# Modulation pieces dealt out by a table, another ScalarE order at the embedding's gate, and low parts of shifted rows in one VectorE and one more ScalarE operation

## What was changed

Four things are edited.

1. *Modulation pieces.* A table `ADA_AT` names the pieces of each step of each block. FFN1 takes pieces 0 to 14: one a step, but two in steps 2, 4, 6 and 8. FFN2 takes 15 to 31: none before step 0, one in step 0, two in steps 1 to 8, none in the last. FFN3 takes 32 to 35 in its steps 0 to 3. SyncE issues each piece's DMA in the iteration whose weights the step converts. The first fold holds blocks 0 to 2 and stands at FFN1's end, with the first gate's halving (so POOL's first gate row is written and read back from there); the second fold, blocks 3 to 7, stays at FFN2's end; the third, block 8, moves into FFN3's step 6, between its gate and up products, where TensorE waits until VectorE has read it. TensorE's loop over FFN3's steps is cut in two around step 6.
2. *ScalarE at the embedding's gate.* The cast of chunk `PGATE + 5` leaves its place before the fourth Sigmoid and goes between the fourth and fifth slice of `row_hi`. The third pair of squares and the first `gain_bias` come ahead of the table load. VectorE makes that chunk's low part between the same slices.
3. *Low parts of shifted rows.* For rows 3, 4 and 5 ScalarE follows each high part by a second operation, which reads the high part back and subtracts the shift into the spare buffer; VectorE then needs one operation for each slice, gain times row minus that. ScalarE's second operation waits for the end of its first.
4. *Shifts.* `gains` also writes the negated shifts (`shift2`, 8 columns) for ScalarE's bias.

TensorE around the fold of block 8, before: the end of its loop over FFN3's steps, the last step's gate and up products (128x512 with `whi`, 128x256 with `wlo`), the fold (32x8) and the first down product.

The diff, cut to its core:

```diff
-ADA_FROM = [0, FSTEP, 32, ADA_PIECES]
-MOD_AT = [0, 2 * KT, 8 * KT, 9 * KT]
+ADA_AT = [{-1: [0], 0: [1], 1: [2], 2: [3, 4], 3: [5], 4: [6, 7], 5: [8], 6: [9, 10], 7: [11], 8: [12, 13], 9: [14]},
...
+FOLD_AT = 6
...
@@ SyncE, ffn
                 for i in range(FSTEP - 1):
+                    pieces = ADA_AT[f].get(i - 1, []) if i else []
                     load(b + 2, cols(b + 2, w1, 256 * i + 256), i)
                     load(b + 3, cols(b + 3, w3, 256 * i + 256), i)
-                    if f == 1 and i:
-                        ada(ADA_FROM[1] + 2 * i)
+                    if len(pieces) > 1:
+                        ada(pieces[0])
                     load(b + 4, rows2(b + 4, w2, 256 * i), i)
...
+                    if pieces:
+                        ada(pieces[-1])
...
                 if j == 0:
-                    ada(FSTEP - 1)
-            ada(ADA_FROM[1])
-            ada(ADA_FROM[1] + 1)
+                    ada(ADA_AT[0][9][0])
...
@@ ScalarE
-            def row_hi(m, gain, shift):
+            def row_hi(m, gain, shift, back=None):
 
                 for k in range(KT):
                     act.wait_ge(sem("h_turned"), 4 * (m - 1) + k // 2 + 1)
                     a_.activation(hh[:, k, :], h_of[m][:, k, :], ACT.Identity, bias=shift(k), scale=gain(k)).then_inc(sem("hhi_ready"), 1)
+                    if m == 3 and k == 3:
+                        hi(PGATE + 5)
+                    if back:
+                        act.wait_ge(sem("hhi_ready"), KT * (m - 1) + k + 1)
+                        a_.activation((nb2 if m == 3 else nb)[:, k, :], hh[:, k, :].bitcast(F32), ACT.Identity, bias=back(k)).then_inc(sem("h_rest"), 1)
...
-            for n in range(3):
+            for n in range(4):
                 gate_sig(n)
                 if n:
-                    row_square(3, 0, n - 1)
-                    gain_square(0, n - 1)
-            hi(PGATE + 5)
-            gate_sig(3)
+                    row_square(3, (n - 1) // 2, (n - 1) % 2)
+                    gain_square((n - 1) // 2, (n - 1) % 2)
+                if n == 2:
+                    gain_bias(0)
             a_.preload_act_table_set("natural_log_exp_and_others")
-            row_square(3, 1, 0)
-            gain_square(1, 0)
-            gain_bias(0)
             gain_root(0)
...
@@ VectorE
             def gains(s):
 
+                v_.tensor_scalar(shift2[:, 8 * s:8 * s + 8], modT[:, 24 * s:24 * s + 8], -1.0, None, ALU.mult)
...
+                    if back:
+                        dve.wait_ge(sem("h_rest"), KT * (m - 3) + k + 1)
+                    less = (nb2 if m == 3 else nb)[:, k, :] if back else hh[:, k, :].bitcast(F32)
+                    v_.scalar_tensor_tensor(hl[:, k, :], h_of[m][:, k, :], gain(k), less, ALU.mult, ALU.subtract).then_inc(sem("hlo_ready"), 1)
+                    if m == 3 and k == 3:
+                        lo(PGATE + 5)
...
             def step(f, b, i):
 
                 last = i == FSTEP - 2
+                if f == 2 and i == FOLD_AT:
+                    modulation(3, psX[:, 3, :], 64, 72)
+                    half_gate(64)
...
                     if n == 2 and f == 0:
-                        modulation(1, psX[:, 0, :], 0, 16)
+                        modulation(1, psX[:, 0, :], 0, 24)
+                        half_gate(16)
                         gains(0)
...
@@ TensorE, ffn
-                    if f == 1 and isinstance(i, int) and i == 0:
-                        ada_fold(3, psA[:, 3, :], 16, 24)
+                    if f == 2 and isinstance(i, int) and i == FOLD_AT:
+                        pe.wait_ge(sem("actf_ready"), FSTEP * f + i + 1)
+                        ada_fold(9, psX[:, 3, :], 64, 72)
+                        pe.wait_ge(sem("mod_set"), 3)
                     pe.wait_ge(sem("actf_ready"), FSTEP * f + i + 1)
                     gemm_wide(b + 3, UP, i)
```

More of the change, by code:

```diff
@@ L834, in _ @@
             gain_root(1)
[L835 removed]
+            row_hi(3, lambda k: gain2[:, k:k + 1], lambda k: modT[:, k:k + 1], lambda k: shift2[:, k:k + 1])
             for t in range(TT):
@@ L1056, in row_scale, with row_lo @@
                         v_.tensor_scalar(nbr[:, t, side(c)], xr[:, t, side(c)], st(rs_at + t), None, ALU.mult).then_inc(sem("h_scaled"), 1)
[L1058 to L1060 removed]
+            def row_lo(m, gain, back=False):
+                for k in range(KT):
                     dve.wait_ge(sem("hhi_ready"), KT * (m - 1) + k + 2 - k % 2)
[L1062 to L1078 removed]
+                    if back:
[4 more added lines that the diff above has]
+                        lo(PGATE + 5)
             v_.memset(ones128[:, :], 1.0 / P)
@@ L1465, in step @@
                     conv(f, b + 2, i, 1)
-                if f == 1 and i == 0:
-                    modulation(2, psA[:, 3, :], 16, 24)
-                    half_gate(16)
                 lo(b + 5, i)
@@ L1500, in ffn @@
                     step(f, b, i)
-                if f == 2:
-                    modulation(4, psX[:, 0, :], 64, 72)
-                    half_gate(64)
-                else:
+                if f < 2:
                     lo(b + 33)
@@ L2204, in ffn @@
                 gate_up(0)
-                if f == 1:
-                    pe.wait_ge(sem("mod_set"), 2)
                 down(b + 4, 0, f, True)
-                with pe.Fori(1, FSTEP - 2) as i:
+                if f == 2:
+                    with pe.Fori(1, FOLD_AT) as i:
+                        gate_up(i)
+                        down(b + 4, i, f, False)
+                    gate_up(FOLD_AT)
+                    down(b + 4, FOLD_AT, f, False)
+                with pe.Fori(FOLD_AT + 1 if f == 2 else 1, FSTEP - 2) as i:
                     gate_up(i)
@@ L2248, in _ @@
             ffn(FFN2, 1, 3)
-            pe.wait_ge(sem("mod_set"), 3)
+            pe.wait_ge(sem("mod_set"), 2)
             row_turn(4, 0)
```

62 lines of the change are left out of this document (17 added, 45 removed).

## The program it belongs to

```
cond = jax.nn.silu(c)
mod = (cond @ ada_w[l] + ada_b[l]).reshape(B, N_SUBLAYERS, 3, D_MODEL)
h = modulate(x, norm_g[l, 0], mod[:, 0, 0], mod[:, 0, 1])
x = x + 0.5 * mod[:, 0, 2][:, None, :] * swiglu(h, ffn1_w1[l], ffn1_w3[l], ffn1_w2[l])
h = modulate(x, norm_g[l, 1], mod[:, 1, 0], mod[:, 1, 1])
y = hybrid_mixer(h, ...)
x = x + mod[:, 1, 2][:, None, :] * y
h = modulate(x, norm_g[l, 2], mod[:, 2, 0], mod[:, 2, 1])
x = x + 0.5 * mod[:, 2, 2][:, None, :] * swiglu(h, ffn2_w1[l], ffn2_w3[l], ffn2_w2[l])

def modulate(x, g, shift, scale):
    return rms_norm(x, g) * (1 + scale[:, None, :]) + shift[:, None, :]
```

## The kernel as it stood

| | us |
|---|---|
| median of three runs | 1009.58 |
| lowest and highest run | 1009.07, 1013.36 |
| the profiled execution | 1015.88 |
| its span, first to last instruction | 1014.1 |
| TensorE (PE) busy | 948.5 (94%) |
| VectorE (DVE) busy | 796.2 (79%) |
| ScalarE (ACT) busy | 535.0 (53%) |

### Profiler output for the unedited kernel

The page is one execution under the profiler, slowest core; times in us unless marked ns, Lnnn a source line. Parts: engine busy times, 40 slices in busy tenths (PEclk is TensorE's granted clock), DMA queues, the critical chain, the costliest instruction groups (busy, mean ns, idle before and its releaser), DMA issues.

```text
span 1014.1 us, 14293 instructions
## 1 busy us (share of the span) xinstructions
PE 948.5 (94%) x5619; PEld 828.6 (82%) x5619; DVE 796.2 (79%) x1062; ACT 535.0 (53%) x686; POOL 9.7 (1%) x13
## 2 busy tenths in 40 slices
PE   6989979999999998898999989999999989999993
PEld 6989847888888887787888878988889788888883
DVE  6797985698989876869999988888965887855552
ACT  4778265554454466735444447556476464444440
POOL 1000000000000000000000000000000000000000
PEclk9999998999999999798999999999999999999997
DMA  7653321677776757298998867553243658655621
GB/s 242 224 184 125 125 84 42 228 263 254 269 242 233 271 190 267 84 227 329 319 380 301 308 177 156 178 167 116 93 125 125 206 170 296 236 194 185 204 86 62
DMA packets 141305, 201.94 MB, mean 199 GB/s; under 512 B 13392, under 2 KB 111690, under 8 KB 141258
## 3 DMA queue, kind: packets, MB, share of 16 engines
q1 hardware_dynamic: 140730, 199.72, 59.9%
q0 software_dynamic: 528, 1.59, 0.5%
HBM read 200.23 MB, written 1.06 MB: 199 GB/s over the span
## 4 chain that ended last, share of the span: by engine, by line
issue 41%; PE 35%; DVE 12%; DMA 5%; ACT 5%; SPq 2%; POOL 0%; DVEq 0%; ACTq 0%; POOLq 0%
PE psX L1860 13%; PE psX L1825 7%; PE psA L2140 3%; PE psA L2141 3%; PE psA L2147 3%; DVE wlo L1023 3%; DMA scr<-in_ada_w 2%; ACT whi L500 2%; DMA raw<-in_w_in 1%; PE psX L1837 1%; DMA gate_rows<-modT 1%; PE psX L1839 1%; PE psX L1838 1%; DVE scr L1207 1%; SPq L374 1%
## 5 line engine op out<-in xcount | busy, mean ns | idle before, releaser
L1023 DVE TENSOR_TENSOR wlo<-raw,whi 128x2048 fp32r<-128x2048 f32 x151 | 345.1, 2287 | 80.4 <-ACT whi L500 80.1
L500 ACT CAST whi<-raw 128x2048 fp32r<-128x2048 f32 x150 | 285.9, 1911 | 119.3 <-PE psA L2147 80.9
L1860 PE MATMUL psX<-hboth,whi 128*128 128x512 f32 x960 | 228.4, 390 | 0.0
L1860 PEld LDWEIGHTS psX<-hboth,whi 128*128 128x128 f32 x960 | 178.1, 188 | 35.6
L1825 PEld LDWEIGHTS psX<-hboth,wlo 128*128 128x128 f32 x1184 | 151.0, 191 | 5.2 <-DVE wlo L1023 0.5
L1825 PE MATMUL psX<-hboth,wlo 128*128 128x256 f32 x1184 | 153.8, 283 | 0.3 <-DVE wlo L1023 0.3
L2140 PE MATMUL psA<-whi,oh 128*128 128x512 f32 x264 | 105.9, 401 | 7.0 <-DVE ol L1449 7.0
L757 ACT COPY scr<-psX 128x512 f32<-128x512 f32 x60 | 35.2, 587 | 137.3 <-PE psX L1825 137.3
L2141 PE MATMUL psA<-whi,ol 128*128 128x512 f32 x264 | 105.1, 398 | 0.0
L2147 PE MATMUL psA<-wlo,oh 128*128 128x512 f32 x264 | 68.6, 391 | 0.0
L2140 PEld LDWEIGHTS psA<-whi,oh 128*128 128x128 f32 x264 | 51.0, 193 | 17.5 <-ACT whi L500 4.1
(11 more groups left out here) (379 smaller groups left out, 1467.3 us busy)
## 6 DMA issues: line engine op xcount, KB each, us to landing
raw<-in_ffn_w SPq DMA_DIRECT2D x66, 1024.0 KB, 5.6
scr<-in_ada_w SPq DMA_DIRECT2D x36, 1024.0 KB, 7.8
raw<-in_w_in SPq DMA_DIRECT2D x33, 1024.0 KB, 5.5
raw<-in_w_ffn_gate SPq DMA_DIRECT2D x11, 1024.0 KB, 5.4
raw<-in_w_ffn_up SPq DMA_DIRECT2D x11, 1024.0 KB, 5.3
raw<-in_w_ffn_down SPq DMA_DIRECT2D x11, 1024.0 KB, 4.9
raw<-in_w_out SPq DMA_DIRECT2D x8, 1024.0 KB, 5.0
raw<-in_w_ple_gate SPq DMA_DIRECT2D x4, 1024.0 KB, 5.0
```

Of the source, the lines that this page charges most:

```text
L500: a_.copy(whi[b % 3][:, :], raw[b % 3][:, :]).then_inc(sem("hi_ready"), 1)
L1023: v_.tensor_tensor(wlo[b % 3][:, :], raw[b % 3][:, :], whi[b % 3][:, :].bitcast(F32), ALU.subtract).then_inc(sem("lo_ready"), 1)
L1860: pe.matmul(psX[:, 2 * n + t, :], kview(whi[b % 3], KT)[:, k, P * t:P * t + P], hboth[:, k, :, :].rearrange("p x s -> p (x s)"), start=(k ...
```

## Timing with the edit

Run time went down by 1.1%.

The changed kernel took 1000.19 us in the median of four runs (999.56 to 1003.34); the kernel before, with one run more, 1011.47 (1009.07 to 1015.15). The ratio is 0.9892, with a 95% interval from 0.9851 to 0.9933. The forecast was 996.6 in a range of 992 to 1004, so the time lies inside, 3.6 us above the middle. Of these, 1.9 are the base (the kernel before is 1011.47 here, and 1009.58 was reckoned with), and 1.7 the change itself (11.3 less by these medians, where 13.0 was forecast).

What follows compares the result with a forecast made beforehand. TensorE, busy 94% of the span, was taken as the bound; terms summing to -13.0 us took the profiled execution from 1015.88 to 1002.9, and, as it was 6.3 above the median, the forecast was 996.6, range 992 to 1004.

Steps and rivals of the forecast that it cites:

- Tail: Kernel's end: with block 8 folded in FFN3's step 6, the closing updates follow the products without waiting for the gate row; -11.6 us.
- Rival 4: Kernel's end: the tail doesn't move, as the row's buffer or POOL's order holds the read-back; 1008.2 us, chance 0.04.
- Fold: FFN3's step 6: TensorE folds and waits until VectorE has added the bias; +0.7 us, bounds 0.4 and 1.2.
- FFN2's start and end: FFN2's second step and end: TensorE no longer waits for low parts and restarts slowly; -6.7 us and -4.4 us.
- rival 2: FFN2's start: still stalls, because its doubled steps ask for five 1 MB loads each; 1003.3 us, chance 0.07.
- Pairs at the mixer and FFN3: First passes there: each high part is followed by a second ScalarE operation, pairs 1.0 us apart; +3.5 us each.
- Embedding's gate and FFN2's first row: Before and in FFN2's first pass: pairs and a mid-row cast cost +3.8 us, less 1.8 won ahead; +2.0 us.
- rival 1: Passes paced by ScalarE: TensorE's clock falls, losing about 3 us at each of mixer and FFN3; 1002.6 us, chance 0.12.
- signs of being wrong: `ol` waits in FFN1, granted clock below 1 behind a paced pass, pairs below 0.9 apart, or a `mod_set` wait above 1.2.
- FFN1's extra pieces: FFN1's steps 2, 4, 6, 8: VectorE falls up to 2.6 us behind and makes it up, hidden; cost 0.
- rival 3: FFN1's doubled steps starve, TensorE waits and restarts slowly, 6.7 us each; all four give 1023.4 us, chance 0.05.
- few tenths: FFN2's end: of 4.7 us only 4.4 were taken, since VectorE's updates behind the weights' low part may come last.

Runs made afterwards that it cites:

- e8: The kernel before the change, with only the ninth block's (block 8's) fold moved into FFN3's step 6: 1003.04 us, 0.9879 of the kernel before.
- e10: The changed kernel, with the first gate row written out behind FFN2's second gate activation instead of at FFN1's end: 1003.94 us, 0.9882 of the kernel before.
- e11: The changed kernel, with the first gate row written behind FFN2's second gate activation in 128 parts of 32 bytes: 1001.98 us, 0.987 of the kernel before.
- e12: The changed kernel, with FFN2's last piece back in its last step, ahead of the hidden values: 1006.46 us, 0.9913 of the kernel before.
- e1: The changed kernel, with the shifted rows' low parts made by two VectorE operations again, without ScalarE's second operation: 992.8 us, 0.9798 of the kernel before.
- e4: The changed kernel run again, unedited, on the chip of e1: 1002.4 us, 0.9916 of the kernel before.
- e9: The changed kernel run again, unedited, as control for e10, e11 and e12: 1001.99 us, 0.9875 of the kernel before.
- e6: The changed kernel, with three modulation pieces moved from FFN1 back to FFN2's start, the gate row's write staying at FFN1's end: 1008.53 us, 0.9943 of the kernel before.

## Afterwards

### Why the prediction was right, and where its sizes were off

- *Tail, -11.6.* Right: 16.05 to 4.46 is -11.6, and e8 shows that it doesn't hang on the rest. Rival 4 falls. One sign was named too tightly: VectorE's idle time before the closing updates was to be below 1 us and is 1.95, since it ends on the products.
- *Fold, +0.7.* FFN3 grew by 0.38, the fold that left its end included. The wait is 0.29, below the 0.45 that the bias and two signals were given.
- *FFN2's start and end, -6.7 and -4.4.* Together -11.1 against a measured -11.92 (the first's own terms, 3.97 and 2.6, make 6.6). The cause of the first was named rightly: e10 puts the write back and gets 4.2 us of it in FFN2, e11 makes it harmless, and rival 2, which put the stall down to the loads, falls. The other part of the 6.7 may need the write and the three pieces together; no run here had both with the rest of the change, so that isn't shown. The second was a little more than forecast: e12 gives 5.95 in FFN2 and takes 0.6 back behind it.
- *Pairs at the mixer and FFN3, +3.5 each.* 11.99 - 8.45 = 3.54 and 11.99 - 8.46 = 3.53. The operation was put at 0.5 and takes 0.509; e1 gets all of it back at FFN3 and 2.8 at the mixer. The 0.03 from a high part's end to its reader stood in no row; the trace shows as much (605.89 to 605.92).
- *Embedding's gate and FFN2's first row, +2.0.* This is the term that was mis-sized: it measures -1.54 + 5.09 = +3.55 in the first profile, 2.26 in e4 and 4.41 in e9. The cast of 1.8 that "stands in the middle as well" was counted as time of ScalarE alone. It also makes TensorE stand 1.91 us, and it then runs at 1.2 GHz, into the next 16 products in some profiles (1.0 more) and not in others (e4). In e4, where the 16 products kept 2.4 GHz, the term is near the forecast. That is rival 1's fall of the clock, and one of the signs of being wrong (a granted clock below 1 behind a paced pass), but by the cast's wait and not by the pacing: at the mixer and FFN3 the waits of 0.26 left TensorE at 2.4 GHz.
- *FFN1's extra pieces, 0.* 175.04 against 175.01. VectorE is busy 16.40 of 16.58 us in one such step, and TensorE never waits:

```profile
282.39:298.97 16.58, 16.58 (x89) 14.35 (x89) 16.40 (x18) 7.76 (x7) 0.00 (x0) 1.00 0.63 215
```

  VectorE makes up its lateness across steps, as forecast, and rival 3 falls.
- *From FFN2's last product to the mixer's first high part:* 0.6 to 0.9 us more in the three profiles of the changed kernel, but only 0.25 in e12, where TensorE waits at FFN2's end as it did before the change. This is the "few tenths" that the prediction kept back at FFN2's end for VectorE's late updates. They start behind a weight's low part, 3.94 us ahead of the last pair of products (596.05, 599.99) where it was 5.24 (605.03, 610.27). ScalarE's cast of the next weight moves with them and stands ahead of a square whose rows are ready at 600.90; VectorE's second scaling then waits longer for ScalarE. Before, then after:

```profile
608.99 1.89 ACT L500 CAST whi<-raw 128x2048 fp32r<-128x2048 f32 x1
...
613.72 0.88 DVE L1056 TENSOR_SCALAR nb<-xr,stat 128x512 f32<-128x512 f32 x2 [0.56 <-ACT stat L519]
```

```profile
600.02 1.88 ACT L495 CAST whi<-raw 128x2048 fp32r<-128x2048 f32 x1
...
601.81 0.62 ACT L502 ACTIVATE nb<-xr 128x512 f32<-128x512 f32 x1
...
604.06 0.88 DVE L1054 TENSOR_SCALAR nb<-xr,stat 128x512 f32<-128x512 f32 x2 [1.03 <-ACT stat L514]
```

  From the last pair to this scaling it is 4.07 where it was 3.45, so 0.62; the other 0.25 of the 0.87 lie in the transposes behind it, where the granted clock is 0.50 (603.5 to 605.5) and was 1.00. This is read from the traces; no run moved the cast alone.
- *Not in the sum:* the mixer takes 191.4 to 191.5 or near 192.4 in one and the same kernel (e4 and e9), so its 0.95 is scatter.

By the two profiles: -1.94 (start), +0.03, -1.54, +5.09, -11.92, +0.87, +3.54, +0.95, +3.53, +0.38, -11.59 make -12.6, where -13.0 was forecast. That agreement is partly luck: without the first, which no edit made, it is -10.7; the 2.3 between are the embedding's row (+1.55), the stretch ahead of the mixer (+0.87) and the mixer (+0.95), less FFN2's surplus (0.8) and the cheaper fold (0.3). Over all runs the change is worth 10 to 13 us. The base of the forecast was low too: three runs gave 1009.58, but the 11 of each later series 1012.33, 1015.14 and 1015.22.

### What to carry to other kernels

An operation that is moved from an engine with slack to the one that paces the products costs close to its length times the blocks, even where it replaces more work than it adds; ask which engine the products wait for block by block, not which is less busy over the span. A round trip through memory at a kernel's end is worth starting several steps early. And a small write in very many parts is to be judged by what is loaded beside it, not by its bytes.

### What the runs showed of the hardware

- A write of 4 KB in 1024 parts of 4 bytes took 9.6 to 14.5 us wherever it stood (9.6 at the end of the kernel before, with no load beside it); beside it 1 MB loads took up to 17.9 us (e6), and the rate fell to 15 GB/s in the stretch shown; in 128 parts of 32 bytes it took 5.7, and the loads 7.0 to 8.5. The Trainium skill's "DMA: Bandwidth & Descriptors", section "Measured (HBM→SBUF, 128 partitions, SWDGE, issued from GpSimd)", calls transfers under 64 KB descriptor-dominated. It measured reads into SBUF; for this write the other way the runs agree in so far as the number of parts, and not the 4 KB, set its time (13.1 in e10, 5.7 in e11), and they show that the transfers beside such a one pay as well.
- ScalarE's high part takes 548 ns where an operation that reads it stands behind it, and 576 where its like does (575 in e1); the pairs start 1.0 apart.
- TensorE kept 2.4 GHz through passes in which it waited 0.26 us of each 1.0, and ran at 1.2 GHz after a single wait of 1.91 (its granted clock fell from 1.00 to 0.50).
